# A decode step with a mixture of 16384 experts: v gathered by expert slot beside u, and summed through scaled identities

### What is the reference?

```python
def peer(x, w_pq, sub_keys, u_tab, v_tab):          # x: normed rows, D_MODEL = 1024; blocks of 128 tokens
    q = (xb @ w_pq).reshape(PEER_BLOCK, PEER_HEADS, 2, PEER_QDIM // 2)
    s = einsum('thpe,pke->thpk', q, sub_keys)       # 8 heads, 2 x 128 keys
    s1, i1 = lax.top_k(s[:, :, 0], 16)
    s2, i2 = lax.top_k(s[:, :, 1], 16)
    ...                                             # 16 best of the 256 sums, per head
    eidx = ...                                      # (128 tokens, 8 * 16 = 128 expert slots)
    gate = softmax(best)
    u = u_tab[eidx]                                 # 128 rows of 1024 for every token
    a = gelu(einsum('td,tkd->tk', xb, u)) * gate
    return einsum('tk,tkd->td', a, v_tab[eidx])     # again 128 rows of 1024 for every token
hp = hp + peer(rmsnorm(hp, g_ffn), ...)
y_prompt = rmsnorm(hp, g_final)
```

### What was edited?

Each turn's v is gathered by the same table and columns as u (partition is token, one gather for one expert slot), one turn behind u instead of 32. Gelu, product with the gates and the stationary are made for each turn: four diagonals, the identity scaled on ScalarE by each slot's coefficients. TensorE multiplies each with its 128 rows of v and adds all 128 slots of a tile up in the same two PSUM banks. The turned tables, the stationary Z and the late use of u's buffers for v are gone.

```diff
-    RING_U, RING_V = 2, 2
+    RING_U, RING_V, RING_D, LAG = 2, 2, 3, 1
+    GELU, COEF, DIAG = 0.5, 0.75, 0.9
-        Z = sb("Z", [P, 4, NS, NS])
+        diag = [sb(f"diag{u}", [P, G, P]) for u in range(RING_D)]
...
                 def rows_of_v():                                   # gpsimd
-                            yield n + SPAN - 2.5
-                            if j == 0:
-                                pool.wait_ge(own.eidT_ready, t + 1)
...
+                            yield n + LAG - 2.5
+                            if n >= RING_V:
                                 pool.wait_ge(own.v_used, n - RING_V + 1)
                             for e in range(G):
-                                token = e * NS + j if t < LAST else e * 8 + j
-                                pool.indirect_dma_start(rows[e][:, :], None, a.peer_v,
-                                                        bass.IndirectOffsetOnAxis(ap=eidT[t % 2][:, token:token + 1], axis=0)
+                                pool.indirect_dma_start(vb[n % RING_V][e][:, :], None, a.peer_v,
+                                                        bass.IndirectOffsetOnAxis(ap=numbers_of(t)[:, slots(t, j, e)], axis=0)
...
+                def coefficients():                                # vector, one for each turn
+                            yield n + COEF
+                            ...
+                            dve.wait_ge(own.gelu_ready, n + 1)
+                            dve.tensor_tensor(coef[:, taken(t, j)], gl[:, taken(t, j)], gates[:, taken(t, j)], ALU.mult).then_inc(own.coef_ready, 1)
...
-                def coefficients():                                # scalar, one for each tile
...
+                def activations():                                 # scalar, one for each turn
+                            yield n + GELU
+                            ...
+                            act.wait_ge(own.dotted, n + 1)
+                            act.activation(gl[:, taken(t, j)], act_in[:, taken(t, j)], ACT.Gelu).then_inc(own.gelu_ready, 1)
+
+                def diagonals():
+                    for t in range(LAST + 1):
+                        width = P if t < LAST else NS
+                        mask = r.ident if t < LAST else fold
+                        for j in range(TURNS(t)):
+                            n = t * SPAN + j
+                            yield n + DIAG
+                            if n >= RING_D:
+                                act.wait_ge(own.v_used, n - RING_D + 1)
+                            act.wait_ge(own.coef_ready, n + 1)
+                            for e in range(G):
+                                ins = act.activation(diag[n % RING_D][:, e, 0:width], mask[:, 0:width], ACT.Copy, scale=coef[:, slots(t, j, e)])
+                            ins.then_inc(own.diag_ready, 1)
...
                 def sums():                                        # tensor
-                            yield n + SPAN + 0.7
...
+                            yield n + LAG + 0.7
+                            if t and j == 0:
+                                pe.wait_ge(own.h_added, 2 * t)
+                            pe.wait_ge(own.diag_ready, n + 1)
+                            pe.wait_ge(v_loaded[n % RING_V], FULL * (n // RING_V + 1))
                             for c in range(2):
                                 if c:
-                                    yield n + SPAN + 0.89
-                                for e in range(4):
-                                    mm = pe.matmul(acc[c][e * NS:(e + 1) * NS, :], Z[:, e, j, :], rows[e][:, c * 512:(c + 1) * 512],
-                                                   start=(j == 0), stop=(j == V_TURNS(t) - 1))
+                                    yield n + LAG + 0.89
+                                for e in range(G):
+                                    mm = pe.matmul(acc[c][0:width, :], diag[n % RING_D][:, e, 0:width], vb[n % RING_V][e][:, c * 512:(c + 1) * 512],
+                                                   start=(j == 0 and e == 0), stop=(j == TURNS(t) - 1 and e == G - 1))
                             mm.then_inc(own.v_used, 1)
```

More of the change, by code:

```diff
@@ L2277, in peer_experts @@
     QUARTERS = P // NS
-    U_TURNS = lambda t: SPAN if t < LAST else NS // G
-    V_TURNS = lambda t: SPAN if t < LAST else NS // G
+    GELU, COEF, DIAG = 0.5, 0.75, 0.9
+    TURNS = lambda t: SPAN if t < LAST else NS // G
     FAR = (LAST + 3) * SPAN
@@ L2289, in peer_experts @@
         eid, gate = [sb(f"eid{u}", [P, SLOTS], U32) for u in range(2)], [sb(f"gate{u}", [P, HP, TOPK]) for u in range(2)]
-        eid_s = sb("eid_s", [P, NS], U32)
-        eidT = [sb(f"eidT{u}", [P, P], U32) for u in range(2)]
+        eid_s, gate_s, fold = sb("eid_s", [P, NS], U32), sb("gate_s", [P, NS]), sb("fold", [P, NS])
         d, ex, sm = sb("d", [P, HP, TOPK]), sb("ex", [P, HP, TOPK]), sb("sm", [P, HP])
@@ L2325, in peer_experts @@
         FULL = 16 * G
[L2326 to L2332, removed]
+        taken = lambda t, j: slice(j * G, j * G + G)
+        slots = lambda t, j, e: slice(j * G + e, j * G + e + 1)
+        numbers_of = lambda t: eid_s if t == LAST else eid[t % 2]
         with nc.Block() as block:
@@ L2367, in residuals @@
                     for t in range(LAST + 1):
-                        yield (t + 1) * SPAN + 4
+                        yield t * SPAN + 4
                         if t:
@@ L2376, in residuals @@
                             sp.wait_ge(tail_s.h_stored, 64)
-                            for j in range(4):
-                                sp.dma_start(h[j * NS:j * NS + 8, :], a.h[SEQ + 8 * j:SEQ + 8 * j + 8, :]).then_inc(own.h_loaded, 16)
+                            sp.dma_start(h[0:NS, :], a.h[SEQ:SEQ + NS, :]).then_inc(own.h_loaded, 16)
                 def results():
                     for t in range(LAST + 1):
-                        yield (t + 2) * SPAN + 4 if t < LAST else FAR
+                        yield (t + 1) * SPAN + 4.5 if t < LAST else FAR
                         sp.wait_ge(own.y_ready, t + 1)
@@ L2386, in results @@
                         else:
-                            for j in range(4):
-                                sp.dma_start(a.y_sample[8 * j:8 * j + 8, :], y[j * NS:j * NS + 8, :]).then_inc(own.stored, 16)
-                    sp.wait_ge(own.stored, 16 * (LAST + 4))
+                            sp.dma_start(a.y_sample[:, :], y[0:NS, :]).then_inc(own.stored, 16)
+                    sp.wait_ge(own.stored, 16 * (LAST + 1))
                 in_time(scores(), rows(), residuals(), results(),
@@ L2397, in rows_of_u @@
                     for t in range(LAST + 1):
-                        for j in range(U_TURNS(t)):
+                        for j in range(TURNS(t)):
                             n = t * SPAN + j
@@ L2403, in rows_of_u @@
                                 if t == LAST:
-                                    pool.wait_ge(own.eid_s_ready, QUARTERS)
+                                    pool.wait_ge(own.sample_spread, 2 * QUARTERS)
                             if n >= RING_U:
@@ L2413, in rows_of_v @@
                     for t in range(LAST + 1):
-                        for j in range(V_TURNS(t)):
+                        for j in range(TURNS(t)):
                             n = t * SPAN + j
-                            yield n + SPAN - 2.5
-                            if j == 0:
-                                pool.wait_ge(own.eidT_ready, t + 1)
[L2419 to L2423, removed]
+                            yield n + LAG - 2.5
+                            if n >= RING_V:
                                 pool.wait_ge(own.v_used, n - RING_V + 1)
-                            rows, loaded = v_places[v_place(n)]
                             for e in range(G):
-                                token = e * NS + j if t < LAST else e * 8 + j
-                                pool.indirect_dma_start(rows[e][:, :], None, a.peer_v,
-                                                        bass.IndirectOffsetOnAxis(ap=eidT[t % 2][:, token:token + 1], axis=0)
-                                                        ).then_inc(loaded, 16)
-                pool.memset(Z[:, :, :, :], 0.0).then_inc(own.zeroed, 1)
+                                pool.indirect_dma_start(vb[n % RING_V][e][:, :], None, a.peer_v,
+                                                        bass.IndirectOffsetOnAxis(ap=numbers_of(t)[:, slots(t, j, e)], axis=0)
+                                                        ).then_inc(v_loaded[n % RING_V], 16)
                 in_time(rows_of_u(), rows_of_v())
@@ L2485, in choose @@
                     yield at + pace * 28
-                    if k:
-                        dve.wait_ge(own.eid_turned, k)
                     step2(dve.scalar_tensor_tensor(out=ef[:, :], in0=num[:, 0, :], scalar=float(NK), in1=num[:, 1, :],
                                                    op0=ALU.mult, op1=ALU.add))
+                    if k > 1:
```

(81 more changed lines are left out.)

17 lines of the change are left out of this document (4 added, 13 removed).

### Where does the old version spend its time?

One profiled execution on the slowest core, in us unless ns is written; L12 is line 12 of the kernel. 1 busy time (PEld: TensorE's weight loads), 2 busy tenths in 40 slices (PEclk: granted clock), 3 DMA queues, 4 the chain that ended last, 5 costly groups with the idle time before them and its releaser, 6 DMA issues.

```text
span 5192.8 us, 53205 instructions
## 1 busy us (share of the span) xinstructions
PE 3294.4 (63%) x16918; PEld 1700.9 (33%) x16918; DVE 2503.8 (48%) x6026; ACT 594.0 (11%) x1574; POOL 2113.5 (41%) x2221
## 2 busy tenths in 40 slices
PE   6699656798688657876865666666643373433345
PEld 3355335576567443222322222222211041100000
DVE  2011233644213576656556666566676554455520
ACT  1000122322000100001001222222200010000000
POOL 0000100100000144666665555555565654567766
PEclk8899876999799878988987888788866556655557
DMA  5912543301445697999999999999999999999999
GB/s 200 318 58 74 181 130 93 90 19 33 165 150 173 225 345 292 411 411 404 413 410 397 396 397 376 379 398 396 378 374 404 408 411 414 412 404 408 395 373 361
DMA packets 579444, 1567.68 MB, mean 302 GB/s; under 512 B 72537, under 2 KB 241721, under 8 KB 577322
## 3 DMA queue, kind: packets, MB, share of 16 engines
q0 software_dynamic: 305664, 1110.68, 54.4%
q1 hardware_dynamic: 218586, 351.88, 19.4%
q10 hardware_dynamic: 54960, 102.27, 5.8%
HBM read 1495.59 MB, written 117.67 MB: 311 GB/s over the span
## 4 chain that ended last, share of the span: by engine, by line
DMA 22%; PE 18%; DVE 13%; POOL 12%; issue 7%; SPq 3%; ACT 1%; ACTq 0%; another core or an unknown queue 0%; DVEq 0%; POOLq 0%
DMA peer_ub<-in_peer_u,peer_eid 12%; DVE peer_ub L2529 8%; POOL peer_ub L2409 6%; DMA peer_vb<-in_peer_v,peer_eidT 5%; POOL peer_vb L2428 5%; PE peer_acc L2653 4%; PE peer_bank L2101 4%; PE peer_bank L1237 2%; SPq L1545 2%; PE peer_bank L2129 1%; PE peer_psc L1252 1%; DMA peer_arena<-in_w_out 1%; PE peer_bank L2153 1%; POOL peer_ub L2428 1%; PE peer_psc L2104 1%
## 5 line engine op out<-in xcount | busy, mean ns | idle before, releaser
L2529 DVE CUSTOM_DVE_ANT_0 peer_ub<-peer_ub,peer_xp 128x1024 f32<-128x1024 f32 x1056 | 1228.7, 1216 | 717.0 <-DMA peer_ub<-in_peer_u,peer_eid 675.8
L2409 POOL DMA_INDIRECT peer_ub<-in_peer_u,peer_eid x1024 | 996.4, 973 | 1228.2 <-DVE peer_act_in L2529 582.3
L2653 PE MATMUL peer_acc<-peer_vb,peer_Z 128*32 128x512 f32 x4000 | 764.7, 879 | 895.5 <-DMA peer_vb<-in_peer_v,peer_eidT 894.9
L2428 POOL DMA_INDIRECT peer_vb<-in_peer_v,peer_eidT x1000 | 971.8, 972 | 508.8 <-issue 274.5
L2653 PEld LDWEIGHTS peer_acc<-peer_vb,peer_Z 128*32 128x32 f32 x4000 | 124.8, 139 | 1288.1 <-DMA peer_vb<-in_peer_v,peer_eidT 1018.5
L268 PE MATMUL proj_acc<-w_in,xT 128*128 128x436 f32 x1152 | 428.1, 535 | 42.4 <-DMA w_in<-in_w_in 39.1
L2101 PE MATMUL peer_bank<-peer_arena 128*128 128x256 f32 (+1 forms) x1152 | 356.3, 462 | 84.2 <-issue 55.3
L1237 PE MATMUL peer_bank<-ident,peer_arena 128*128 128x128 f32 x1024 | 219.2, 320 | 162.8 <-DVE peer_arena L1422 130.1
L268 PEld LDWEIGHTS proj_acc<-w_in,xT 128*128 128x128 f32 x1152 | 221.0, 192 | 249.3 <-issue 244.2
L2101 PEld LDWEIGHTS peer_bank<-peer_arena 128*128 128x128 f32 x1152 | 222.5, 195 | 211.3 <-issue 190.5
L488 POOL TENSOR_TENSOR lat_ytmp<-lat_y,lat_ytab 128x192 f32<-128x192 f32 x36 | 21.7, 602 | 639.6 <-DMA lat_ytab<-in_rope_dil 637.4
(11 more groups left out here) (406 smaller groups left out, 4125.8 us busy)
## 6 DMA issues: line engine op xcount, KB each, us to landing
peer_arena<-in_gate_blocks SPq DMA_DIRECT2D x72, 512.0 KB, 3.3
peer_arena<-in_cache_mla ACTq DMA_DIRECT2D x256, 144.0 KB
peer_arena<-in_cache_mla SPq DMA_DIRECT2D x256, 144.0 KB
out<-in_cache_dil ACTq DMA_DIRECT2D x8, 4088.0 KB, 86.9
peer_arena<-in_query_blocks SPq DMA_DIRECT2D x48, 512.0 KB, 6.7
peer_arena<-in_cache_dil SPq DMA_DIRECT2D x144, 128.0 KB, 11.2
peer_ub<-in_peer_u,peer_eid POOLq DMA_INDIRECT x1024
peer_vb<-in_peer_v,peer_eidT POOLq DMA_INDIRECT x1000
```

The costliest lines, as they stand in the source:

```text
L2409: pool.indirect_dma_start(ub[n % RING_U][e][:, :], None, a.peer_u, bass.IndirectOffsetOnAxis(ap=at, axis=0)).then_inc(u_loaded[n % RING_U] ...
L2428: pool.indirect_dma_start(rows[e][:, :], None, a.peer_v, bass.IndirectOffsetOnAxis(ap=eidT[t % 2][:, token:token + 1], axis=0)).then_inc(l ...
L2529: ins = dve.tensor_tensor_reduce(out=ub[n % RING_U][e][:, :], in0=ub[n % RING_U][e][:, :], in1=xp[:, :], scale=1.0, scalar=0.0, op0=ALU.mu ...
L2653: mm = pe.matmul(acc[c][e * NS:(e + 1) * NS, :], Z[:, e, j, :], rows[e][:, c * 512:(c + 1) * 512], start=(j == 0), stop=(j == V_TURNS(t) - 1))
```

### What were the times without the change?

| | |
|---|---|
| median of 3 runs | 5186.27 us (5185.36 to 5196.89) |
| profiled execution | 5194.44 us, span 5192.8 us |
| busy share | PE 63%, DVE 48%, POOL 41%, ACT 11% |
| mean granted TensorE clock | 0.783 of full |
| moved | 1567.68 MB, of it 1110.68 MB by the gathers' queue |
| chain that ended last | DMA 22%, PE 18%, DVE 13%, POOL 12% |

### Did it help?

Slower: a run takes 7.1% more time than it did.

| | median | ratio to before, 95% interval |
|---|---|---|
| before | 5190.67 us | |
| with the change | 5556.73 us (5554.4 to 5563.65) | 1.0707 [1.0688, 1.0726] |

The kernel is 366 us slower, and slower than the forecast's whole range. The profiled execution has a span of 5561.9 us at a mean granted clock of 0.887. It moves as many bytes as before, 1567.86 MB against 1567.68 MB.

What follows compares the result with a forecast made beforehand. The prediction took full DMA engines to bound the expert stage, with TensorE as a new rival in the first stretch. Its terms summed as 5186 + 170 + 35 - 168 = 5223, so 5225 us, range 5110 to 5400.

Steps and rivals of the forecast that it cites:

- direction: Whole kernel: slower put first at chance 0.61, against 0.27 faster and 0.12 within 0.3%.
- the size of this cost: TensorE's full-width sums of v: 16 passes of 0.48 us, so 7.7 us a turn, one running behind another.
- the first stretch: Expert stage's first 92 turns of u: DMA 1134 us and PE about 1150 us bound each other; 1200 us, 170 more.
- the middle nineties: First stretch: granted clock rising from 0.84 if PE is denser, bringing PE time from 1264 to about 1150 us.
- the shorter schedule: Expert stage: some 32 turns of v, 2.1 MB each, move from the end into the first stretch; no bytes go away.
- 5115 us: Strongest way to a faster kernel: PE clock stays high, bytes alone bind the first two stretches; faster had chance 0.27.
- room on ScalarE: Gelu, coefficients and diagonals per turn go to ACT and DVE, which have room: ACT 65 us of 1030.
- the second stretch: Expert stage, 73 turns: bytes unchanged, PE 457 + 562, about 1020 us; taken as 1035 us, 35 more.
- its way to 5400 us: Slow case: the chain through ACT, or a clock that stays low, holds back the v buffers, giving 5400 us.
- the third stretch: End of expert stage: 32 turns of v gone, 556 MB becomes 488 MB; 1225 us, 168 less; PE has room.
- the three terms: Changes by stretch of the expert stage: first 170 us more, second 35 us more, third 168 us less.

### Why was the prediction wrong?

**The main cause.** The kernel is 366 us slower because TensorE's sums of v lost their neighbours in the array, and because the longer sums stood in two blocks in each turn. Before, four products with 32 stationary columns, each writing its own 32 partitions of PSUM, ran side by side; with 128 columns they run one behind another. The sums' busy time rose from 803 to 2098 us for the same 4224 passes. With the change kept whole but its products narrowed to 32 columns and set side by side (which leaves out three quarters of each product's tokens), the kernel took 5131.4 us, 0.9891 [0.9874, 0.9907] of the kernel before; the full width put alone into the old kernel, in one run, took it from 5190 to 5649 us. With the wide products spread one by one over the turn, the sums whole, it took 5326.4 us. The Trainium skill, "TensorE: Matmul & The Clock Gate", section "Why this matters for your kernels", says that products with few stationary columns run together when each output lands in its own group of 32 partitions, with 2.38 times the speed for three. The trace agrees, with four: 0.50 us of busy time a pass against 0.19 us in the narrowed run, 2.6 times, at granted clocks of 0.89 and 0.79.

**Right: direction, and the size of this cost.** The forecast put slower first and priced a turn of full-width sums at 16 x 0.48 = 7.7 us from another group of the same shape. Measured: 2098 us over 264 turns, 7.9 us. In the first stretch (92 turns of u, 1770 to 2800 us before) it put 92 turns of such sums beside about 556 us of other work, and took 1150 us of TensorE's time at a better clock; TensorE was busy 1185 us there, at a clock of 0.96 where "the middle nineties" was said.

**Right: what the shorter schedule brings.** The forecast moved 32 turns of v from the end into the first stretch and named 5115 us as the time if bytes alone bound the kernel. The run with narrow products, bound by bytes at a DMA share of 1.01 to 1.02, took 5131.4 us. It came there by less work on TensorE, at a granted clock of 0.79, and not by the high clock that the forecast had made the condition for 5115 us; in the changed kernel the clock was 0.96 in the first stretch, and bytes alone did not bind.

**Right: room on ScalarE.** Gelu and diagonals per turn raised its busy time from 11% to 22% of the span; with a plain copy in place of gelu, and its 116 table loads gone, the kernel took 5547.4 us, 9 us less, and the intervals overlap.

**Too low: the first stretch.** 1200 us were forecast where TensorE's 1150 and the DMA's 1134 us bound each other; it took 1280 us. Two nearly full resources did not overlap to within 50 us of the larger one: TensorE ran 1185 us and idled 95. Where those 95 us come from wasn't tested; spreading the sums won nothing in this stretch.

**The step that failed: the second stretch.** For the next 73 turns of u (2800 to 3800 us before) the forecast added TensorE's other work, 457 us, to 562 us of sums, got about 1020 us, and took 1035 us for the stretch, 35 more than before. Up to 4290 us TensorE's work was even less, 968 us, and that took 1240 us; all 73 turns took 1280 us. The step took busy time for time: it put the waits at next to nothing, and so supposed that nearly all of the 349 us of idle time on TensorE (1000 less 651) would be filled by the longer sums. That time stood between the steps of an attention chain that passes from TensorE to VectorE and ScalarE and back, in a fixed order of instructions. The sums stood in that order as two blocks of 3.6 to 4.0 us, not in those gaps. So they grew by 375 us (194 to 569), and of the idle time only 78 us went; 271 us stayed. With the eight products of a turn set one by one over the turn, the products unchanged, the kernel took 5326.4 us, 230 us less; from 3200 to 4000 us a turn fell from 17.5 to 14.2 us, TensorE's idle time in it from 3.8 to 1.9 us, and its busy share rose from 78% to 87%. The forecast did name v buffers held back, with a chain through ScalarE or a low clock as the reason, as its way to 5400 us; three buffers instead of two, which took those waits away, gave only 33 us (5524.0 us).

**Right: the third stretch**, 1225 us forecast, 1232 measured from 4330 us to the end, 1393 before; the turns of v that left it are a real gain.

So the three terms missed by 80, 245 and 7 us, which is the 332 us between 5225 and 5557. Read along the runs: the shorter schedule gives 58 us back (5190 to 5131), full-width products cost 195 us even when spread (5131 to 5326), and their two blocks in a fixed order cost 230 us more (5326 to 5557). That split follows this order of runs; narrow products in the same two blocks took 5131 us, so the last 230 us need wide products too. Spreading them also raised the granted clock from 3200 to 4000 us from 0.86 to 0.96. Of the 3.3 us that a turn gained there, 1.9 us is idle time and 1.4 us is less busy time; how much of that busy time is the clock and how much is products that overlap wasn't separated.

### What carries over to other kernels?

Four products with 32 stationary columns, each writing its own quarter of the partitions, cost much less than four full-width ones (0.19 against 0.50 us a pass here); before a rewrite to full width, count passes times busy time per pass (busy over count, not the mean), and see whether the engine has it. Idle time between the steps of a chain in a fixed order need not be room: here 375 us more work in blocks filled 78 of 349 idle us. When an engine that was idle a third of the time gets longer work, try that work in its smallest pieces, spread over the turn between the chain's steps; here that was worth 230 us.

### What did the runs show of the hardware?

A mean duration can fall while the cost rises: 879 ns a pass before, four side by side, against 650 ns one behind another; busy time per pass went from 0.19 to 0.50 us.

TensorE's granted clock rose with its busy share: in the third stretch from 0.61 of the upper level at 41% busy before to 0.87 at 74% after, and in the second from 0.81 to 0.86, while the first went from 0.84 to 0.96. In the narrow kernel, from 3050 to 4290 us, TensorE was 56% busy at 0.75. In the spread kernel, from 3200 to 4000 us, it was 87% busy at 0.96 where the two blocks had 78% at 0.86. How much of the wide products' cost the clock took back wasn't separated.

Taking a wait away need not shorten anything: 955 us of the v gathers' waits for TensorE vanished with a third buffer for v, the u gathers' waits for VectorE rose from 265 to 1150 us, and the kernel gained 33 us.
